# An encoder trunk with routed experts: other load order, bias masking in pieces, router products in column strips

### What does this kernel compute?

```python
def encoder_layer(x, c, ...):
    mod = jnp.dot(jax.nn.silu(c), w_ada) + b_ada
    sh1, sc1, gt1, sh2, sc2, gt2 = jnp.split(mod, 6, axis=-1)
    hn = rmsnorm(x, g_mix) * (1 + sc1) + sh1
    x = x + gt1 * token_mixers(hn, w_in, sink, q_gain, k_gain, rpb, g_grp, w_out)
    hn = rmsnorm(x, g_ffn) * (1 + sc2) + sh2
    x = x + gt2 * expert_choice_ffn(hn, w_router, w_gate, w_up, w_down)
    return x

def token_mixers(hn, ...):           # proj = hn @ w_in, then three groups of heads
    # A: window of 128, with sink; B: dense; C: 8 x 16 neighbourhood with bias rpb
    sc = jnp.einsum('bqhd,bqnhd->bhqn', qr, kg) * scale + bias_r   # group C
    return jnp.dot(merged, w_out)

def expert_choice_ffn(hn, w_router, ...):
    aff = jax.nn.softmax(jnp.dot(hf, w_router), axis=-1)           # 16 experts
    gate, idx = lax.top_k(aff.T, cap)                              # 64 tokens each
    # silu(xe @ w_gate) * (xe @ w_up) @ w_down, added back to the tokens
```

### What does the change do?

Load order: x waits for the second block of modulation weights, only the identity comes first of the constants, the skewed bias rows are written later, and the first stage of the second layer takes the `w_in` chunks in the order 1, 2, 3, 0. The streamed modulation sums come two slots later. The masking of the bias is four operations, one a head, in slots 1, 3, 5 and 7. The router product takes the router as the stationary operand in four column strips of 32; VectorE copies the strips out, and a second product adds them. The copy of the second sequence of x to the residual is gone, and so is the reload of the residual behind the second sequence.

```diff
+BIAS_AT, SKEW_AT = (1, 3, 5, 7), 40
...
-def chunks(i):
-    return (0, 1, 2, 3) if i == 0 else (2, 1, 0, 3)
+def chunks(it, i):
+    if i == 0:
+        return (1, 2, 3, 0) if it == SEQS else (0, 1, 2, 3)
+    return (2, 1, 0, 3)
...
-            out += [(name, c, k) for at, name in ((2 * n + 2, "ada_sum"), (2 * n + 3, "ada_turn")) if at == k]
-        if s == 0 and k == 19:
+            out += [(name, c, k) for at, name in ((2 * n + 4, "ada_sum"), (2 * n + 5, "ada_turn")) if at == k]
+        if s == 0 and k == 20:
             out.append(("mod_turn", 0, k))
+        if k in BIAS_AT:
+            out.append(("bias", BIAS_AT.index(k), k))
...
-                    if s == 0 and n == 1:
+                    if n == 1:
                         load_out(layer)
...
-                    for n in range(MIX_CHUNKS):
+                    for n in (1, 2, 3, 0) if s == 0 and layer else range(MIX_CHUNKS):
...
-                    if s == 0:
-                        load_ada(layer, s)
-                    else:
+                    load_ada(layer, s)
+                    if not streamed(layer, s):
                         load_out(layer)
...
-                    if s:
-                        load_ada(layer, s)
...
-            pool.dma_start(con[:, :], consts[:, :]).then_inc(consts_in, 16)
+            pool.dma_start(con[:, 0:P], consts[:, 0:P]).then_inc(consts_in, 16)
...
+            pool.dma_start(con[:, P:C_END], consts[:, P:C_END]).then_inc(rest_in, 16)
...
-                pool.wait_ge(bias_in, it * 128 + 128)
-                bias = bias_c[:, :, :, :].rearrange("p h m c -> p (h m) c")
-                pool.tensor_tensor(bias, mask_c.unsqueeze(1).to_broadcast([P, 56, GRID]), bias, ALU.subtract)\
-                    .then_inc(bias_ready, 1)
-                if s and layer + 1 < LAYERS:
-                    pool.wait_ge(proj_used, it + 1)
-                    skew(layer + 1)
-                if it == 0:
-                    pool.dma_start(x_d[SEQ:SEQS * SEQ, :], x[SEQ:SEQS * SEQ, :]).then_inc(scattered, 16)
...
+                    if kind == "slot" and k == SKEW_AT and s and layer + 1 < LAYERS:
+                        pool.wait_ge(proj_used, it + 1)
+                        pool.wait_ge(biased, k)
+                        skew_pad(layer + 1)
+                        skew(layer + 1)
+                    if kind == "bias":
+                        pool.wait_ge(bias_in, it * 128 + 128)
+                        pool.wait_ge(biased, k)
+                        pool.tensor_tensor(bias_c[:, i, :, :], mask_c.unsqueeze(1).to_broadcast([P, 14, GRID]), bias_c[:, i, :, :],
+                                           ALU.subtract).then_inc(bias_ready, 1)
...
-            skew(0)
+            skew_pad(0)
             prepare(0)
             meet(epoch(0, 0))
+            skew(0)
...
+            act.wait_ge(slot_loaded[ADA_SLOT[1]], 16)
             for i in range(TILES):
                 act.dma_start(X[i][:, :], x[i * P:(i + 1) * P, :]).then_inc(x_in[i], 16)
...
-                    if kind == "router_1":
+                    if kind == "router_1" and s == 0:
                         act.wait_ge(x_out, it * 64 + (16 * i + 16))
-                        if i == 0:
-                            act.wait_ge(scattered, layer * 256 + 16)
-                        act.dma_start(X[i][:, :], x_d[bass.ds((s * -SEQ) + (SEQ + i * P), P), :]).then_inc(x_in[i], 16)
+                        src = x_d if layer else x
+                        act.dma_start(X[i][:, :], src[SEQ + i * P:SEQ + (i + 1) * P, :]).then_inc(x_in[i], 16)
...
-                for i in range(TILES):
-                    act.wait_ge(x_in[i], layer * 48 + 48)
...
-                                if k == 12:
-                                    dve.wait_ge(bias_ready, 1)
+                                if k < 16:
+                                    dve.wait_ge(bias_ready, st - 11)
...
+                    if kind == "router_0":
+                        dve.wait_ge(side_full, side_at[kind, i])
+                        dve.tensor_copy(strips, bank[7][:, 0:P]).then_inc(side_free, 1)
...
-                    if kind in ("router_0", "router_1"):
-                        half = int(kind[-1])
-                        if not half:
-                            side_turn(i)
-                        for kk in range(4 * half, 4 * half + 4):
-                            ins = pe.matmul(bank[7][:, 0:EXPERTS], hT[1][:, kk, :], router[:, kk, :],
-                                            start=(kk == 0), stop=(kk == KT - 1))
-                        if half:
-                            ins.then_inc(side_full, 1)
-                            side += 1
+                    if kind == "router_0":
+                        side_turn(i)
+                        for kk in range(KT):
+                            ins = pe.matmul(bank[7][STRIP * (kk % 4):STRIP * (kk % 4) + STRIP, 0:P], router[:, EXPERTS * kk:EXPERTS * kk + STRIP],
+                                            hT[1][:, kk, :], start=(kk < 4), stop=(kk >= 4))
+                        ins.then_inc(side_full, 1)
+                        side += 1
+                    if kind == "router_1":
+                        side_turn(i)
+                        pe.matmul(bank[7][:, 0:EXPERTS], strips, picked, start=True, stop=True).then_inc(side_full, 1)
+                        side += 1
```

More of the change, by code:

```diff
@@ L35 @@
 SPLIT_FROM = 8
-C_ID, C_MASKA, C_MASKC, C_ROPE, C_SUM, C_END = 0, 128, 512, 576, 1600, 1602
+C_ID, C_MASKA, C_MASKC, C_ROPE, C_SUM, C_PICK, C_END = 0, 128, 512, 576, 1600, 1602, 1618
 STRIP = 32
@@ L120, in epoch, with projected @@
     return 1 + layer * (SEQS + 2) + stage
-def chunks(i):
-    return (0, 1, 2, 3) if i == 0 else (2, 1, 0, 3)
-def projected(i, ch):
-    return MIX_CHUNKS * i + chunks(i).index(ch) + 1
+def chunks(it, i):
+    if i == 0:
+        return (1, 2, 3, 0) if it == SEQS else (0, 1, 2, 3)
+    return (2, 1, 0, 3)
+def projected(it, i, ch):
+    return MIX_CHUNKS * i + chunks(it, i).index(ch) + 1
 def schedule(layer, s):
@@ L145, in schedule @@
     return out
-SIDE_END = ("ada_sum", "ada_turn", "mod_turn", "merged_0", "merged_1", "out_03", "out_13", "normed_0", "normed_1", "router_1")
+SIDE_END = ("ada_sum", "ada_turn", "mod_turn", "merged_0", "merged_1", "out_03", "out_13", "normed_0", "normed_1", "router_0", "router_1")
 def sides(layer, s):
@@ L189, in trunk @@
         mask_c = con[:, C_MASKC:C_MASKC + GRID]
+        picked = con[:, C_PICK:C_PICK + EXPERTS]
         summed = con[:, C_SUM:C_SUM + SEQS]
@@ L197, in trunk @@
         bias_c = sb("bias_c", [P, 4, 14, GRID])
-        router = sb("router_w", [P, KT, EXPERTS])
+        router = sb("router_w", [P, KT * EXPERTS + STRIP - EXPERTS])
         gain_b = sb("gain_b", [P, 6, HD])
@@ L212, in trunk @@
         og = nat[:, 0:D]
+        strips = nat[:, D:D + P]
         oT = nat[:, D:D + 512]
@@ L258, in trunk @@
         started = sem("started")
-        consts_in, passed = sem("consts_in"), sem("passed")
+        consts_in, rest_in, passed = sem("consts_in"), sem("rest_in"), sem("passed")
         arrived, released = sem("arrived"), sem("released")
@@ L474, in _ @@
             pool.wait_ge(started, 3)
+            pool.memset(router[:, KT * EXPERTS:], 0.0)
+            pool.dma_start(con[:, P:C_END], consts[:, P:C_END]).then_inc(rest_in, 16)
             def powers(at, count, n):
@@ L480, in powers, with skew_pad @@
                     .then_inc(rstd_ready, 1)
-            def skew(layer):
[L484 to L488, removed]
+            def skew_pad(layer):
+                pool.memset(pads[layer][:, :], 0.0).then_inc(pad_ready, 1)
+                pool.wait_ge(pad_ready, layer + 1)
+                pool.dma_start(pads[layer][:, 48:48 + COL_OFF],
+                               rpb[layer:layer + 1, :, :, :].rearrange("l h r c -> (l h r) c")).then_inc(skew_in, 16)
+            def skew(layer):
                 pool.wait_ge(skew_in, layer * 16 + 16)
-                pool.dma_start(skew_d[:, :, :], pad[:, :].unsqueeze(1).to_broadcast([4 * ROW_OFF, GRID, 128])).then_inc(skew_out, 16)
+                pool.dma_start(skew_d[:, :, :], pads[layer][:, :].unsqueeze(1).to_broadcast([4 * ROW_OFF, GRID, 128])).then_inc(skew_out, 16)
             def prepare(layer):
-                pool.dma_start(router[:, :, :],
+                pool.dma_start(router[:, 0:KT * EXPERTS].rearrange("p (k e) -> p k e", e=EXPERTS),
                                w_router[layer:layer + 1, :, :].rearrange("l (k p) e -> (l p) k e", p=P)).then_inc(layer_in, 16)
@@ L552, in experts @@
                         gather(e + GATHERS)
-                    pool.wait_ge(scattered, layer * 256 + 16 * e + 16)
+                    if layer or e:
+                        pool.wait_ge(scattered, layer * 256 + 16 * e)
                     pool.sem_inc(added, 1)
@@ L577, in _ @@
                 meet(epoch(layer + 1, 0), quiet=True)
-                pool.wait_ge(scattered, layer * 256 + 272)
```

(27 more changed lines are left out.)

### Where does the old version spend its time?

One profiled execution on the slowest core, in us unless ns is written; L12 is line 12 of the kernel. 1 busy time (PEld: TensorE's weight loads), 2 busy tenths in 40 slices (PEclk: granted clock), 3 DMA queues, 4 the chain that ended last, 5 costly groups with the idle time before them and its releaser, 6 DMA issues.

```text
span 2793.7 us, 31601 instructions
## 1 busy us (share of the span) xinstructions
PE 2396.9 (86%) x11734; PEld 1734.8 (62%) x11734; DVE 1867.8 (67%) x3032; ACT 1319.4 (47%) x2107; POOL 376.0 (13%) x253
## 2 busy tenths in 40 slices
PE   3977987959958999999959789788995799999993
PEld 2644655525636888888836456555564688888882
DVE  1545554437548999999844466454754999999994
ACT  1314333115407777777632243131541677777771
POOL 1011000112002111111100110001100111111112
PEclk7989888979968999999979898789997899999997
DMA  9146015070049999999960641132003899999994
GB/s 321 21 164 213 31 46 140 0 231 16 31 166 321 388 388 386 387 387 382 365 192 1 210 145 46 71 92 83 16 31 141 324 381 387 389 385 387 390 369 156
DMA packets 215464, 599.42 MB, mean 215 GB/s; under 512 B 36414, under 2 KB 51022, under 8 KB 215280
## 3 DMA queue, kind: packets, MB, share of 16 engines
q1 hardware_dynamic: 194496, 522.21, 50.4%
q0 software_dynamic: 15824, 58.27, 7.6%
q10 hardware_dynamic: 4992, 16.92, 1.7%
HBM read 555.62 MB, written 43.84 MB: 215 GB/s over the span
## 4 chain that ended last, share of the span: by engine, by line
PE 75%; DVE 10%; DMA 8%; issue 4%; ACT 1%; SPq 1%; POOL 1%; PEld 0%; POOLq 0%; DVEq 0%; PEldq 0%; ACTq 0%
PE bank L1435 12%; PE bank L1437 12%; PE bank L1436 12%; PE bank L1267 7%; DMA ring_a<-in_w_ada 4%; PE bank L1317 4%; PE bank L1341 3%; PE bank L1330 3%; PE bank L1369 2%; PE bank L1371 2%; PE bank L1370 2%; PE bank L1263 2%; PE bank L1265 2%; PE bank L1264 2%; DMA ring_w<-in_w_ada 2%
## 5 line engine op out<-in xcount | busy, mean ns | idle before, releaser
L1098 DVE TENSOR_TENSOR feed_lo<-feed,feed_hi 128x1024 fp32r<-128x1024 f32 x768 | 888.2, 1219 | 84.8 <-ACT feed_hi L727 82.7
L727 ACT ACTIVATE feed_hi<-feed 128x1024 fp32r<-128x1024 f32 x768 | 749.4, 1051 | 203.8 <-PE bank L1437 99.1
L1267 PE MATMUL bank<-ring,hT 128*128 128x512 f32 x512 | 228.9, 602 | 0.0
L479 POOL TENSOR_TENSOR stat<-stat,neg_half 128x1 f32<-128x1 f32 (+2 forms) x88 | 70.5, 801 | 1100.4 <-DVE stat L1014 588.1
L678 ACT ACTIVATE pbuf<-pbuf,smin 128x256 f32<-128x256 f32 (+2 forms) x192 | 117.8, 614 | 207.6 <-DVE smin L921 207.3
L1435 PE MATMUL bank<-feed_hi,hid_hi 128*128 128x512 f32 x512 | 204.5, 399 | 9.1 <-DVE hid_lo L1120 9.1
L1435 PE MATMUL bank<-feed_hi,merged_hi 128*128 128x512 f32 x512 | 206.5, 403 | 1.1 <-DVE merged_lo L1105 1.1
L1435 PE MATMUL bank<-feed_hi,xe_hi 128*128 128x512 f32 x512 | 204.8, 400 | 0.0
L1437 PE MATMUL bank<-feed_hi,merged_lo 128*128 128x512 f32 x512 | 203.5, 397 | 0.0
L1437 PE MATMUL bank<-feed_hi,hid_lo 128*128 128x512 f32 x512 | 203.5, 397 | 0.0
L1437 PE MATMUL bank<-feed_hi,xe_lo 128*128 128x512 f32 x512 | 202.6, 396 | 0.0
(11 more groups left out here) (195 smaller groups left out, 4259.3 us busy)
## 6 DMA issues: line engine op xcount, KB each, us to landing
feed<-in_w_gate SPq DMA_DIRECT2D x64, 2048.0 KB, 11.5
feed<-in_w_up SPq DMA_DIRECT2D x64, 2048.0 KB, 10.9
feed<-in_w_down SPq DMA_DIRECT2D x64, 2048.0 KB, 10.4
ring_a<-in_w_ada SPq DMA_DIRECT2D x40, 1024.0 KB, 5.2
ring<-in_w_in SPq DMA_DIRECT2D x16, 2048.0 KB, 14.5
ring<-in_w_out SPq DMA_DIRECT2D x8, 2048.0 KB, 14.4
X<-residual ACTq DMA_DIRECT2D x24, 512.0 KB, 3.4
ring_w<-in_w_ada SPq DMA_DIRECT2D x4, 2048.0 KB, 19.6
```

Source lines behind the costliest of these rows:

```text
L727: act.activation(feed_hi[q % HIGHS][:, kk, :], feed[q % FEED][:, kk, :], ACT.Copy).then_inc(feed_hi_ready, 1)
L1098: dve.tensor_tensor(feed_lo[q % FEED][:, kk, :], feed[q % FEED][:, kk, :], full(feed_hi[q % HIGHS][:, kk, :]), ALU.subtract).then_inc(feed ...
L1267: ins = pe.matmul(out, hT[i % 2][:, k, :], ring[ch][:, k, :], start=(k == 0), stop=(k == KT - 1))
```

### How long did it take before?

| what | value |
|---|---|
| median of 3 runs (lowest to highest) | 2796.44 us (2788.18 to 2801.45) |
| profiled execution, its time and span | 2795.56 us, 2793.7 us |
| busy: TensorE, VectorE, ScalarE, GpSimd | 2396.9, 1867.8, 1319.4, 376.0 us |
| mean granted TensorE clock | 0.908 |
| HBM read, written | 555.62 MB, 43.84 MB |
| GB/s in the first slice of 70 us | 321 |
| chain that ended last: TensorE, VectorE, DMA, issue | 75%, 10%, 8%, 4% |

### Faster or slower?

Change in run time: -1.1%.

| | before | changed |
|---|---|---|
| median (lowest to highest), 8 runs each | 2794.87 us (2785.53 to 2816.57) | 2766.35 us (2748.54 to 2774.09) |
| ratio, 95% interval | | 0.9892 (0.9857 to 0.9927) |
| profiled execution, its time and span | 2795.56 us, 2793.7 us | 2764.93 us, 2763.1 us |
| mean granted TensorE clock | 0.908 | 0.909 |

A forecast was written before the change was run, and what follows sets the result against it. TensorE was taken to set the pace in the expert products, with the change acting outside them. Start 12, masking 23, copy 8, router 10, reload and order 2 sum to 55 us; 2796 less 55 is 2741 us, range 2712 to 2770.

The forecast's parts named there:

- The masking costs 7.7 us in each of four stages: Ahead of the attention slots: the GpSimd masking slows a VectorE multiply on the path, 7.7 us per stage, 31 us in all.
- As pieces it comes back as 4 us in each of two stages and is hidden in the two others, net 23 us: Slots 1 to 7: 2 us masking blocks, hidden behind weight waits in two stages, about 4 us each in two; net 23 us.
- Dropping the copy brings 8 us: Before the 12.26 us modulation weight wait: dropping the copy of x removes 2 MB read and written, about 8 us.
- The start gains 12 us: First modulation weight wait, 44.43 us: holding back x and the bias rows takes about 4 MB, or 12 us, off it.
- The router gains 10 us: Router product, 3.45 us per tile: column strips need half, with one more VectorE hand-over; 10 us net of 16 tiles.
- The prediction's case for a slower kernel: Pieces block VectorE, router hand-over stalls TensorE 1 us per tile, start moves its wait; about 2812 us, chance of slower 0.03.
- Reload and load order bring 2 us: Layer boundary: dropping the unread reload and reordering the second layer's input weights bring 2 us; no such wait on the chain.

### Why was the prediction right in direction, with a gain nearly twice too large?

The direction and the range held (2766 us within 2712 to 2770 us), the range by 4 us at its upper end; the sum did not: 55 us were forecast, 30 us came. The main cause of the gain is that two things no longer stand ahead of the attention slots: the masking, which held VectorE for 7.6 us in each of four stages, and the copy of x, which held the DMA queues for 8.4 us when the first stage's modulation weights were due. Moving the masking alone, in four pieces, also sent the copy off earlier and gave a ratio of 0.9927 (0.9891 to 0.9962), 20 of the 30 us. The copy removed alone gave 0.9967 (0.9931 to 1.0002), which is not resolved in the total. The largest loss, 12 to 16 us, is one that no step named: new columns in two tiles moved all tiles behind them in on-chip memory. With two unused tiles that restore the old addresses modulo 256 bytes the changed kernel has a ratio of 0.9833 (0.9795 to 0.9870) instead of 0.9892, and the old kernel with the new addresses is slower, 1.0044 (1.0006 to 1.0083).

Step by step:

- *The masking costs 7.7 us in each of four stages.* Right: between the last unsplit projection product and the first score lay 16.4 us before and 8.9 us after, in every stage. The Trainium skill, page "SBUF — State Buffer", section "Who interferes with whom", says that a VectorE instruction with two SBUF inputs contends with a GpSimd instruction that reads SBUF. The trace agrees: VectorE's multiply ahead of the slots took 8.26 us beside the 7.9 us masking, and 0.56 us once the masking had moved.
- *As pieces it comes back as 4 us in each of two stages and is hidden in the two others, net 23 us.* The net failed. Alone the pieces gained 19 us, but part of that was the copy's, which they also cleared out of the way. With the rest of the change in place, putting the masking back as a whole cost only 8 us (2774.31 against 2766.35 us, not resolved), and its slots took 17 us less. The step asked only whether weight waits would hide the cost. They also hide the gain: in the third stage the second chunk of modulation weights came 27.8 us behind the last unsplit projection product before and 28.3 us after, although the scores began 7.6 us sooner.
- *Dropping the copy brings 8 us.* The mechanism was right. With the copy gone alone, the first two loads of the first stage's weights landed after 5.2 and 7.5 us instead of 11.5 and 13.8 us, and the slots of that stage were 13.5 us shorter; the total was 9 us shorter by the ratio, not resolved. But the step added it to the masking's gain, and the two share it.
- *The start gains 12 us.* Mis-sized: the first modulation products ended at 50.4 us before and 46.3 us after. In six profiled executions with the new start they ended at 45.9 to 47.4 us, in four with the old one at 49.0 to 50.7 us, so it is about 4 us. The bias rows did leave this wait (issued at 52.7 instead of 11.3 us), but x waits for the second block only: its 2.1 MB are issued from 27.5 us and have landed by 42.3 us, before the last block at 43.0 us. A dip of the queues lies in this wait in both kernels (to 151 to 191 GB/s before, 61 to 174 after), so moving x and the bias rows did not remove it; packets of about 2 KB on GpSimd's queue took over 1 us each in it. Starting x later, or the small loads, was not tried.
- *The router gains 10 us.* Wrong: with the old product back the kernel took 2761.65 us, no more than the 2766.35 us with strips. The products fell from 3.6 to 1.08 us a tile (medians of 16), but the second hand-over made TensorE wait 18.5 us instead of 3.2 us in 12 tiles. That is less than half of the 34 us that the products saved in all; the rest does not show in the total. The prediction's case for a slower kernel had named this stall.
- *Reload and load order bring 2 us.* Not resolved. The order that the step left out is that of the second stage: three row loads stood ahead of the modulation weights there. Undoing the new order alone brought the first sum of that stage 14 us later and left the total as it was (2765.05 us).

The prediction's case for a slower kernel was also added up wrongly. By its own terms (nothing from the masking and the start, 16 us lost at the router, 8 and 2 us still gained by the copy and the load order) it ends at 2802 us and not at 2812 us.

The parts do not add up to the whole either, so it is in part luck that 30 us came out inside the range. With the old addresses the change is worth 47 us by the ratio. The masking in pieces, with the copy that it clears, is 20 us of that, the start about 4 us, and the strips show nothing. Some 20 us belong to parts that were not tried alone, such as the later modulation sums, or whose effect the runs do not resolve.

Part of the gain came with a higher granted clock of TensorE. Its mean was 0.902 to 0.904 in three groups of 8 to 15 runs of the kernel before, and 0.911 in the 8 runs of the changed kernel. A straight line of time against clock through these runs puts the two kernels 14 us apart at an equal clock (an estimate), about half of the 30 us. Why the changed kernel was granted more is not shown.

How the addresses cost 12 to 16 us is settled only in part. The expert products account for 5.4 us: 4608 of them, whose starts are 1.18 ns further apart. The rest lies in the attention stages, where the clock differs too: over the whole profiled executions it was 0.909 and 0.921 for the changed kernel with new and old addresses, and 0.899 and 0.908 for the kernel before with new and old ones. The clock is the smaller part. On one chip, 15 runs of the kernel before and 9 of it with the new addresses lie on two lines along which 0.001 of clock is worth 2.4 us, and at an equal clock the new addresses are still 9 us slower (an estimate). Whether the addresses also lower the clock, and which of the moved tiles matters, stays open.

### What carries over to other kernels?

Before a wait is counted as gained, look at which wait ends next: a stage that runs into a stream of weights keeps only what the stream comes sooner by. Two gains that clear the same wait are not added; try each alone and each undone. A tile that grows by a few columns moves all tiles behind it: keep their addresses with padding, or measure the padding by itself, before the change is judged.

### What did the runs show of the hardware that was not expected?

A shift of 64 to 128 bytes in on-chip addresses changes the speed of TensorE's products: the mean distance between the starts of successive expert products (steps of 260 ns and more left out) was 232.52 to 232.53 ns in every profiled kernel with the old addresses modulo 256 bytes, and 233.70 to 233.72 ns in every one with the new ones. GpSimd's indirect writes react the other way. They lie off the path. The groups of the kernel before, and then of the same kernel with two unused tiles that give it the new addresses:

```profile
L556 POOL DMA_INDIRECT residual<-nat,idx_t x16 | 83.3, 5205 | 496.5 <-DVE nat L1129 496.5
```

```profile
L558 POOL DMA_INDIRECT residual<-nat,idx_t x16 | 42.4, 2651 | 537.5 <-DVE nat L1131 537.5
```

By the profile, an indirect write takes GpSimd 5.21 us at one placing and 2.65 us at the other, with the same code.
